# A hybrid decoder layer on eight cores: first key tiles k-major, paired 1 MB weight transfers, and the up-projection's relu and square on ScalarE

## The chip, the cores and the metric

The kernel runs on all 8 NeuronCores of one Trainium2 chip. Each core computes 64 of the 512 tokens of the output; there is no traffic between cores. The metric is the device time of the slowest core in microseconds (us). A profiled execution records one core, here core 3, the slowest.

## The reference

One decoder layer with 2048 channels on a sequence of 512 tokens, all in float32:

```
h = rms_norm(x) ; proj = h @ w_in            # q|k|v, z, a, b, xb, yb, two merge gates
o_gdn = gated_deltanet(conv+silu of q,k,v; decay from a, beta from b; 8 heads of 128) * silu(z)
o_lru = rglru(conv of xb, gates from two block-diagonal products) * gelu(yb)
merged = sigmoid(g1) * (o_gdn @ w_branch_gdn) + sigmoid(g2) * (o_lru @ w_branch_lru)
x = x + merged @ w_out
x = x + relu(rms_norm(x) @ w_up)^2 @ w_down  # 2048 -> 8192 -> 2048
return rms_norm(x)
```

The recurrences (k, v and xb) need all tokens up to a core's own; everything else is wanted for the core's own 64 tokens only.

## The kernel before

**Weights.** All weight matrices except the tiny ones are laid out on the host as one stream of 480 pieces, `w_stream`, each 128 partitions x 1024 floats (512 KB, rows of 4 KB). A piece is two halves of 512 columns. SyncE (its DMA queue is SP's) loads them in order into slots: `w_raw` has RAW = 9 slots; once the last x tile has been multiplied, the activations' memory is free and `w_more` adds MORE = 13. `load(n)` (L507) waits until the slot's previous piece has been split by VectorE, and until piece n - 4 has landed (LAND = 5 semaphores).

**Split.** TensorE multiplies float32 as three products of a rounded high part and a low part. `split(n)` on ScalarE (L920) rounds a piece into `w_hi`, `split(n)` on VectorE (L1177) subtracts and writes `w_lo`. There are SPLIT = 4 buffers; ScalarE and VectorE split LOOK = 3 pieces ahead of TensorE and wait for `piece_done` of the piece that used the buffer.

**Tiles.** "Wide" tiles (k0..k7, v0..v7, x0..x7) have 128 weight columns times all 512 tokens and 16 channel blocks k; each block is three matmuls (L702). A half piece holds four blocks. "Own" tiles (y, z, q, g: gates and queries; l, d: branch projections; o: w_out; u: up-projection, 16 tiles; w: down-projection) have 512 columns for the 64 own tokens, two matmuls per half (L714). PSUM banks 0, 1, 6 serve the tiles in turn; a tile that starts waits for `bank_free` of its bank. Segment 0 holds k0..k3, v0..v3, y0, y1; its first half of the wide halves comes alone, tile by tile.

**Start.** For each channel block, ScalarE writes `act_hi` (L1128, x times the norm's gain, rounded) and the square of x into `sq0`, two buffers (L1132); VectorE writes `act_lo` (L1554). During tile k0 TensorE also adds up the squares: one float32 matmul with `ones` per block into bank B_N (L698), recorded as two passes. x comes in four transfers of 1 MB with pieces 0 and 1 between; the other pieces follow after all of x. From the sum ScalarE makes the root (L926) and VectorE the reciprocal `rstd` (L1206); every wide tile is scaled by `rstd` when it leaves its bank.

**Plan.** `build_schedule` fixes one order of jobs for all engines. Each piece gives ticks (a wide tick is 6 matmuls, cost 1.3; an own half 0.45, roughly us). `put(job, index, base, offsets)` hangs the stages of a job to ticks. A `conv` job (CONV_AT, 11 stages for k tiles) begins at its tile's end: stage 0 scales and frees the bank, stages 0 to 3 are the taps, 4 tanh, 5 the product, 6 the square, 7 a norm matmul (L846), 8 a reciprocal, 9 a scale matmul (L854), 10 the scaling. `invert` and `apply` are the delta rule; a `fold` job ends an own tile: ScalarE copies the bank (L1083, L1085), TensorE folds its two halves (L884), and then, for u tiles, VectorE copies PSUM to `small` (L1537) and multiplies by its relu (L1539), ScalarE rounds (L1120), VectorE subtracts (L1544). SP walks the same plan: it loads up to RAW - 1 pieces ahead of the tick's piece, and also fetches gate weights (L552) and keys and values (L545), for which it waits at their tick.

**Memory.** `before_merge` holds `act_hi` and `act_lo` (64 KB per partition), then the tensors of the convolutions, of the recurrent branch and of the delta rule. `after_merge` lies over the first of these and on: `lru_s`, `mix_l`, `x1`, `w_more`, then `o_s`, `mix`, `u_s`; `h2_s` is in `mlp`.

Of the kernel before, what the change touches and what calls it, by code (L numbers as in the profile page):

```python
# [30 lines left out]
P = 128  # L31
# [43 lines left out]
RAW, SPLIT, LOOK = 9, 4, 3  # L75
LAND = 5
MORE = 13
# [34 lines left out]
WIDE_TICK, OWN_TICK = 1.3, 0.45  # L112

# [22 lines left out]
def build_schedule():  # L136
# [22 lines left out]
    for n, (wide_names, own_names) in enumerate(SEGMENTS):  # L159
        begin = len(halves)  # L160
        wide = [h for word in wide_names.split() for h in halves_of(word)]
        own = [h for word in own_names.split() for h in halves_of(word)]
        if n == 0:

            head = len(wide) // 2
            order = wide[:head] + spread(wide[head:], own)
        else:
            order = spread(wide, own)
        for h in order:
            half(*h)  # L170
        spans.append((begin, len(halves)))
# [40 lines left out]
    def put(job, index, base, offsets):  # L212
        at = base
# [4 lines left out]
        return at  # L218

    merge = first_tick[of_name["d", 0]]  # L220
    for m, (kind, index, _, _, last) in enumerate(tiles):
        end = end_tick[last]
        if m == 0:
            put("norm", 0, end, (0, 6.0))
        if (kind, index) == ("v", 0):
            put("decay", 0, end, (6.0, 8.0, 17.0, 19.0, 22.0, 28.0, 34.0))
        if kind in "kv":
            put("conv", m, end, CONV_AT[kind])
        elif kind == "x":

            assert index == 0 or end >= lru_end, (index, end, lru_end)

            hurry = 0.45 if index == HEADS - 1 else 1.0
            lru_end = put("lru", m, end, [hurry * at for at in LRU_AT])
# [40 lines left out]
FIRST_AHEAD = LAST_WIDE + RAW  # L275


def raw_slots():

    slots, before, holds = [], [], {}  # L280
    for n in range(len(PIECES)):
        slot = n % RAW
        if n >= FIRST_AHEAD:
            turn = (n - FIRST_AHEAD) % (RAW + MORE)
            slot = RAW + turn if turn < MORE else (FIRST_AHEAD + turn - MORE) % RAW
        slots.append(slot)
        before.append(holds.get(slot))
        holds[slot] = n
# [3 lines left out]
RAW_SLOT, RAW_BEFORE = raw_slots()  # L292

# [13 lines left out]
def build_program(nc, x_t, w_stream, w_ab_in, ab_par_in, par_in, conv_par_in, token_mask_in, lru_w_a, lru_w_x, out):  # L307
    ctx = ExitStack()
    with ctx:
# [18 lines left out]
        rstd = sb("rstd", [P, T])  # L328
        r_own = sb("r_own", [P, 2, TO])
# [17 lines left out]
        with ExitStack() as before_merge:  # L347
# [8 lines left out]
            with ExitStack() as both:  # L356
# [11 lines left out]
                with ExitStack() as units:  # L368
# [8 lines left out]
                    attn, qd = [sb(n, [P, GH, TO], where=units) for n in ("attn", "qd")]  # L377
        with ExitStack() as after_merge:

            lru_s = sb("lru_s", [P, HEADS, 2, TO], F32R, after_merge)  # L380
            mix_l = sb("mix_l", [P, KT, TO], where=after_merge)
            x1 = sb("x1", [P, KT, TO], where=after_merge)
            w_more = sb("w_more", [P, MORE, PIECE], where=after_merge)

            o_s = sb("o_s", [P, HEADS, 2, TO], F32R, after_merge)
            mix = sb("mix", [P, 2, FB, TO], where=after_merge)
            u_f = mix
            u_s = sb("u_s", [P, FKT, 2, TO], F32R, after_merge)
        with ExitStack() as mlp:
            h2_s = sb("h2_s", [P, KT, 2, TO], F32R, mlp)  # L390
# [7 lines left out]
        w_loaded = [sem(f"w_loaded{s}") for s in range(LAND)]  # L398
        w_hi_ready = sem("w_hi_ready")
        w_split = [sem(f"w_split{s}") for s in range(LAND)]  # L400
# [4 lines left out]
        x_loaded = [sem(f"x_loaded{t}") for t in range(4)]  # L405
# [61 lines left out]

        def tile_wait(engine, m):
# [37 lines left out]
        def _(sp):  # L506
            def load(n):  # L507
                slot = RAW_SLOT[n]
                if RAW_BEFORE[n] is not None:

                    sp.wait_ge(w_split[RAW_BEFORE[n] % LAND], RAW_BEFORE[n] // LAND + 1)
                elif slot >= RAW:

                    tile_wait(sp, X_TILES[-1])
                if n >= LAND:
# [3 lines left out]
                sp.dma_start(raw(n), w_stream[n]).then_inc(w_loaded[n % LAND], 16)  # L519
# [36 lines left out]
            for t in range(4):  # L556
                ksl = slice(t * KT // 4, (t + 1) * KT // 4)
# [10 lines left out]
            for n, part, jobs in walk():  # L568
                if n is not None and part == 0 and n >= 1:
# [4 lines left out]
                    while loaded <= min(upto, len(PIECES) - 1):  # L574
                        load(loaded)
                        loaded += 1
                for job, index, stage in jobs:
# [79 lines left out]
        def _(pe):  # L657
# [31 lines left out]
            def wide(n, j, q):  # L689
# [15 lines left out]
                return mm  # L705
# [119 lines left out]
            for at, (n, part, jobs) in enumerate(walk()):  # L825
                if n is not None:
                    if part == 0:
                        pe.wait_ge(w_split[n % LAND], n // LAND + 1)
# [82 lines left out]
        def _(act):  # L911
# [3 lines left out]
            def split(n):  # L915
                act.wait_ge(w_loaded[n % LAND], 16 * (n // LAND + 1))
# [5 lines left out]
            def norm(r, s):  # L922
                if s == 0:
                    if r == 0:
                        act.wait_ge(sq0_used, KT)
# [142 lines left out]
            def fold_step(m, s):  # L1068
# [40 lines left out]
                if s == 2 and kind in "ow":  # L1109
# [14 lines left out]
            for k in range(KT):  # L1124
                if k % 4 == 0:
                    act.wait_ge(x_loaded[k // 4], 16)
# [6 lines left out]
                if k < 2 * LOOK and k % 2 == 0:  # L1133
                    split(k // 2)
# [8 lines left out]
            for n, part, jobs in walk():  # L1143
                if n is not None and part == 0 and n + LOOK < len(PIECES):
# [26 lines left out]
        def _(dve):  # L1171
# [3 lines left out]
            def split(n):  # L1175
                dve.wait_ge(w_hi_ready, n + 1)
                tt(w_lo[:, n % SPLIT, :], raw(n), w_hi[:, n % SPLIT, :].bitcast(F32), ALU.subtract)\  # L1177
                    .then_inc(w_split[n % LAND], 1)
# [294 lines left out]
            def fold_step(m, s):  # L1473
# [57 lines left out]
                if s == 1 and kind == "u":  # L1531
                    dve.wait_ge(fold_done, i + 1)
                    if index >= 2:
                        dve.wait_ge(u_hi, index - 1)
                        dve.wait_ge(u_ready, index - 1)
# [14 lines left out]
            for k in range(KT):  # L1550
# [5 lines left out]
                if k < 2 * LOOK and k % 2 == 0:  # L1556
                    split(k // 2)
# [3 lines left out]
            dve.wait_ge(sq0_used, KT)  # L1561
            dve.wait_ge(conv_par_loaded, 16)
            chain.then(nc.vector.memset(xpad_t[0][:, 0:CONV - 1], 0.0))
            for n, part, jobs in walk():
                if n is not None and part == 0 and n + LOOK < len(PIECES):
# [92 lines left out]
```

## Time and profile before

| what | us |
|---|---|
| median of 3 runs | 1201.73 |
| all three | 1201.73, 1226.27, 1201.58 |
| the profiled execution | 1192.94 |
| its span on core 3 (slowest; cores 1181.3 to 1191.0) | 1191.0 |

Busy over the span: TensorE 1030.1 us (86%), VectorE 906.8 (76%), ScalarE 693.7 (58%). The program moves 272 MB per core, 228 GB/s over the span. These are averages over stages with different limits, so the slices and the windows count for more than the totals. The median and the profiled execution differ by about 9 us: sums from the trace are made against the profiled execution.

### The profile page before, as it was taken

To read this page: it belongs to the slowest core of one execution; us is meant where nothing else is said; L and a number is where in the kernel's file an instruction comes from. 1 tells how busy PE (TensorE), PEld (TensorE's weight loads), DVE (VectorE), ACT (ScalarE), POOL (GpSimd) and SP (SyncE) were. 2 spreads that over 40 slices of the span, in tenths; PEclk is the share of its full clock that TensorE was granted. 3 is DMA by queue.
4 is the path that set the end of the run, shared out by engine and by line. 5 is a ranking of instruction groups with operands and counts; after the bars stand their busy time and mean duration, and the time that the engine had idled before them with its cause. 6 is when DMAs were issued, how large, how long until landed. Compare 5 with 4: busy or idle time off the path is not lost.

```text
span 1191.0 us, 13650 instructions; the slowest of 8 cores (1181.3 to 1191.0 us)
## 1 busy us (share of the span) xinstructions
PE 1030.1 (86%) x4774; PEld 772.1 (65%) x4774; DVE 906.8 (76%) x1158; ACT 693.7 (58%) x810; POOL 16.1 (1%) x46
## 2 busy tenths in 40 slices
PE   4999989989989989889987788999888777777777
PEld 2677767877778778777765676676655454444455
DVE  3556598776787679888866778999988787777776
ACT  4645534444334256565446466988867676666664
POOL 2000000000000000000000000000000000000000
PEclk9989999998989989999988798999999999999988
DMA  9433557454736537565626888999999999999994
GB/s 292 135 92 103 192 176 166 141 180 139 189 130 184 152 115 208 170 198 176 177 81 185 255 288 267 332 326 331 323 322 326 316 316 331 334 328 330 334 323 173
DMA packets 93268, 272.00 MB, mean 228 GB/s; under 512 B 11248, under 2 KB 29808, under 8 KB 92688
## 3 DMA queue, kind: packets, MB, share of 16 engines
q1 hardware_dynamic: 91856, 266.87, 71.4%
q0 software_dynamic: 1344, 4.26, 0.9%
q8 instruction: 38, 0.62, 0.2%
q14 instruction: 30, 0.25, 0.1%
HBM read 266.31 MB, written 4.78 MB: 228 GB/s over the span
## 4 chain that ended last, share of the span: by engine, by line
DMA 37%; PE 35%; DVE 17%; ACT 5%; issue 4%; SPq 1%; DVEq 0%; ACTq 0%
DMA w_more<-w_stream_in 20%; DMA w_raw<-w_stream_in 17%; PE ps L702 14%; PE ps L714 7%; PE ps L723 6%; DVE w_lo L1177 6%; ACT w_hi L920 2%; DVE y_t L1186 2%; PE ps L884 1%; PE ps L717 1%; PE ps L810 1%; DVE s_t L1356 1%; PE ps L698 1%; PE ps L854 1%; PE ps L871 1%
## 5 line engine op out<-in xcount | busy, mean ns | idle before, releaser
L1177 DVE TENSOR_TENSOR w_lo<-w_raw,w_hi 128x1024 fp32r<-128x1024 f32 x285 | 344.6, 1222 | 129.6 <-ACT w_hi L920 126.8
L920 ACT ACTIVATE w_hi<-w_raw 128x1024 fp32r<-128x1024 f32 x285 | 296.1, 1054 | 190.1 <-PE ps L714 82.4
L1177 DVE TENSOR_TENSOR w_lo<-w_more,w_hi 128x1024 fp32r<-128x1024 f32 x195 | 234.7, 1223 | 45.7 <-ACT w_hi L920 43.5
L920 ACT ACTIVATE w_hi<-w_more 128x1024 fp32r<-128x1024 f32 x195 | 203.5, 1058 | 69.6 <-DMA w_more<-w_stream_in 54.7
L702 PE MATMUL ps<-act_hi,w_hi 128*128 128x512 f32 x384 | 173.1, 451 | 1.2 <-DVE w_lo L1177 1.2
L702 PE MATMUL ps<-act_hi,w_lo 128*128 128x512 f32 x384 | 155.9, 406 | 0.0
L702 PE MATMUL ps<-act_lo,w_hi 128*128 128x512 f32 x384 | 155.9, 406 | 0.0
L714 PE MATMUL ps<-w_hi,u_s 128*128 128x512 f32 x256 | 115.8, 452 | 38.4 <-DVE w_lo L1177 36.2
L714 PE MATMUL ps<-w_hi,own_s 128*128 128x512 f32 x288 | 128.1, 445 | 11.3 <-DVE w_lo L1177 9.3
L714 PE MATMUL ps<-w_hi,h_s 128*128 128x512 f32 x256 | 112.7, 440 | 18.8 <-DVE w_lo L1177 17.9
L714 PE MATMUL ps<-w_lo,own_s 128*128 128x512 f32 x288 | 116.9, 406 | 0.0
L714 PEld LDWEIGHTS ps<-w_hi,u_s 128*128 128x128 f32 x256 | 50.2, 196 | 88.4 <-DVE w_lo L1177 80.9
L714 PE MATMUL ps<-w_lo,u_s 128*128 128x512 f32 x256 | 104.5, 408 | 0.0
L714 PE MATMUL ps<-w_lo,h_s 128*128 128x512 f32 x256 | 102.6, 401 | 0.0
L702 PEld LDWEIGHTS ps<-act_hi,w_hi 128*128 128x128 f32 x384 | 75.0, 195 | 22.8 <-issue 6.0
L702 PEld LDWEIGHTS ps<-act_lo,w_hi 128*128 128x128 f32 x384 | 75.2, 196 | 20.8 <-issue 6.8
L702 PEld LDWEIGHTS ps<-act_hi,w_lo 128*128 128x128 f32 x384 | 74.8, 195 | 18.2
L714 PEld LDWEIGHTS ps<-w_hi,h_s 128*128 128x128 f32 x256 | 49.4, 193 | 56.0 <-DVE w_lo L1177 48.0
L714 PEld LDWEIGHTS ps<-w_hi,own_s 128*128 128x128 f32 x288 | 56.9, 198 | 36.4 <-DVE w_lo L1177 21.1
L884 PE MATMUL ps<-fold,own_sum 128*128 128x64 f32 x368 | 53.2, 288 | 18.5 <-ACT own_sum L1083 12.4
L884 PEld LDWEIGHTS ps<-fold,own_sum 128*128 128x128 f32 x368 | 49.4, 202 | 28.2 <-ACT own_sum L1083 17.2
L714 PEld LDWEIGHTS ps<-w_lo,own_s 128*128 128x128 f32 x288 | 56.9, 198 | 14.4 <-issue 1.5
(271 smaller groups left out, 1254.0 us busy)
## 6 DMA issues: line engine op xcount, KB each, us to landing
w_raw<-w_stream_in SPq DMA_DIRECT2D x285, 512.0 KB, 6.2
w_more<-w_stream_in SPq DMA_DIRECT2D x195, 512.0 KB, 6.3
x_raw<-x_t_in SPq DMA_DIRECT2D x4, 1024.0 KB, 12.6
kv_scratch<-s_t POOLq DMA_DIRECT2D x16, 256.0 KB, 2.8
g_bc<-gb_scratch SPq DMA_DIRECT2D x8, 256.0 KB, 8.7
b_bc<-gb_scratch SPq DMA_DIRECT2D x8, 256.0 KB, 11.4
ks<-kv_scratch SPq DMA_DIRECT2D x8, 256.0 KB, 2.9
vs<-kv_scratch SPq DMA_DIRECT2D x8, 256.0 KB, 3.3
```

Of the source, the lines that this page charges most:

```text
L698: nc.tensor.matmul(ps[:, B_N, :], ones[:, :], sq0[:, k % 2, :], start=k == 0, stop=k == KT - 1)\
L702: mm = nc.tensor.matmul(ps[:, bank, :], wt[:, n % SPLIT, w], a[:, k, :], start=first and kk == 0 and i == 0, stop=last and kk == WIDE_K - ...
L714: mm = nc.tensor.matmul(ps[:, bank, :], a[:, k0, :, :].rearrange("p s t -> p (s t)"), w, start=first and i == 0, stop=last and i == 1)
L717: mm = nc.tensor.matmul(ps[0:2 * NB, B_N, :], bef_s[:, k0, :, :].rearrange("p s t -> p (s t)"), w, start=first and i == 0, stop=last and i ...
L723: mm = nc.tensor.matmul(out4[:, h, :], lhs[:, h, :], rhs[:, h], start=True, stop=True)
L810: mm = nc.tensor.matmul(ps[0:2 * HEADS, B_N, :], wt[:, w], a[:, k, :], start=k == 0 and j == 0, stop=k == KT - 1 and j == 2)
L854: mm = nc.tensor.matmul(ps[:, B_N, c * P:(c + 1) * P], rs_t[:, c:c + 1].to_broadcast([P, P]), ident[:, :], start=True, stop=True)
L871: nc.tensor.matmul(ps[:, B_N, :], w_gx[:, :], xc[:, :], start=True, stop=True).then_inc(gx_done, 1)
L884: mm = nc.tensor.matmul(ps[:, bank, f * width + n0:(f + 1) * width], own_sum[:, i % 2, f * P:(f + 1) * P], fold[:, :], start=True, stop=True)
L920: run(w_hi[:, n % SPLIT, :], raw(n), ACT.Copy).then_inc(w_hi_ready, 1)
L1177: tt(w_lo[:, n % SPLIT, :], raw(n), w_hi[:, n % SPLIT, :].bitcast(F32), ALU.subtract)\
L1186: tap = stt(out=y, in0=padded[:, at + j:at + j + n], scalar=weight(j), in1=y if j else bias, op0=ALU.mult, op1=ALU.add)
```

## The change

1. In segment 0 the halves of k0, k1 and k2 are sorted by channel block: first blocks 0 to 3 of all three tiles, then 4 to 7, and so on. Six pieces instead of three are split during the start, at blocks 0, 2, 5, 8, 11, 14. Convolutions follow each other at least until the earlier one's stage 5.
2. x comes in five transfers (2, 2, 4, 4, 4 blocks). The squares are added up by VectorE into `sq_sum` (the memory of `rstd`), and one matmul after k0's last block sums over partitions.
3. RAW = 8, MORE = 14. From piece FIRST_AHEAD (158, before 159) on, pieces are loaded in pairs of 1 MB with rows of 8 KB; a pair waits for both slots and for the third group before it. `w_stream` is laid out in pairs, so a single piece is half of each 8 KB row. `w_split` is one semaphore.
4. `mix`, `lru_s`, `mix_l`, `h2_s`, `u_s` move behind `act_lo`; `x1`, `o_s`, `w_more` lie over `act_hi` and `act_lo`.
5. For u tiles relu and square are two ScalarE operations on its own wait for the fold.

```diff
-RAW, SPLIT, LOOK = 9, 4, 3
+RAW, SPLIT, LOOK = 8, 4, 3
+MORE = 14
-MORE = 13
+GROUP, GROUPS_LAND = 2, 4
+FIRST = (("k", 0), ("k", 1), ("k", 2))
+FIRST_SPLITS = {0: 0, 2: 1, 5: 2, 8: 3, 11: 4, 14: 5}
+X_PARTS = (0, 2, 4, 8, 12, 16)
...
-            head = len(wide) // 2
-            order = wide[:head] + spread(wide[head:], own)
+            first = [h for h in wide if h[:2] in FIRST]
+            first.sort(key=lambda h: h[2])
+            wide = [h for h in wide if h[:2] not in FIRST]
+            head = max(0, len(wide) // 2 - len(first) // 2)
+            order = first + wide[:head] + spread(wide[head:], own)
...
-            put("conv", m, end, CONV_AT[kind])
+            conv_read = put("conv", m, max(end, conv_read), CONV_AT[kind])[5]
...
-FIRST_AHEAD = LAST_WIDE + RAW
+FIRST_AHEAD = (LAST_WIDE + RAW) // GROUP * GROUP
...
+            def load_group(n):
+                group = (n - FIRST_AHEAD) // GROUP
+                for at in range(GROUP):
+                    slot_wait(n + at)
+                if group < GROUPS_LAND - 1:
+                    ahead = FIRST_AHEAD - 1
+                    sp.wait_ge(w_loaded[ahead % LAND], 16 * (ahead // LAND + 1))
+                else:
+                    ahead = group - (GROUPS_LAND - 1)
+                    sp.wait_ge(group_loaded[ahead % GROUPS_LAND], 16 * (ahead // GROUPS_LAND + 1))
+                sp.dma_start(raw_group(n), w_stream[n // GROUP]).then_inc(group_loaded[group % GROUPS_LAND], 16)
...
-                        pe.wait_ge(sq0_ready, k + 1)
-                        nc.tensor.matmul(ps[:, B_N, :], ones[:, :], sq0[:, k % 2, :], start=k == 0, stop=k == KT - 1)\
-                            .then_inc(sq0_used, 1)
...
+                    if m == 0 and k == KT - 1:
+                        pe.wait_ge(sq0_used, KT)
+                        nc.tensor.matmul(ps[:, B_N, :], ones[:, :], sq_sum[:, :], start=True, stop=True)\
+                            .then_inc(x_ss_done, 1)
...
+                if s == 1 and kind == "u":
+                    act.wait_ge(fold_done, i + 1)
+                    run(small[:, index % 2], bank4(bank, TO), ACT.Relu).then_inc(bank_free[bank], 1)
+                    if index >= 2:
+                        act.wait_ge(u_hi, index - 1)
+                        act.wait_ge(u_ready, index - 1)
+                    act.wait_ge(bank_free[bank], uses + 1)
+                    run(u_f[:, index % 2], small[:, index % 2], ACT.Square).then_inc(u_f_ready, 1)
...
-                    nc.vector.tensor_copy(small[:, index % 2], bank4(bank, TO)).then_inc(bank_free[bank], 1)
-                    dve.wait_ge(bank_free[bank], uses + 1)
-                    stt(out=u_f[:, index % 2], in0=small[:, index % 2], scalar=0.0, in1=small[:, index % 2],
-                        op0=ALU.max, op1=ALU.mult).then_inc(u_f_ready, 1)
...
+                dve.wait_ge(sq0_ready, k + 1)
+                if k == 0:
+                    nc.vector.tensor_copy(sq_sum[:, :], sq0[:, 0, :]).then_inc(sq0_used, 1)
+                else:
+                    dve.wait_ge(sq0_used, k)
+                    tt(sq_sum[:, :], sq_sum[:, :], sq0[:, k % 2, :], ALU.add).then_inc(sq0_used, 1)
+                if k in FIRST_SPLITS:
+                    split(FIRST_SPLITS[k])
```

## Rows read from the trace of the kernel before

**Rows 1.** The page's busy tenths in 40 slices, DMA engines

```profile
DMA  9433557454736537565626888999999999999994
```

**Rows 2.** Window 63:91, core 3: PE, PEld, DVE, ACT, POOL busy; clock, DMA, GB/s

```profile
63.00:91.00 28.00, 27.90 (x126) 22.70 (x125) 13.15 (x19) 12.43 (x14) 1.23 (x2) 0.92 0.32 95
```

**Rows 3.** The chain that ended last: shares, then start us, us, what

```profile
DMA 37%; PE 35%; DVE 17%; ACT 5%; issue 4%; SPq 1%; DVEq 0%; ACTq 0%
...
737.16 6.55 DMA w_more<-w_stream_in
...
1162.20 6.48 DMA w_more<-w_stream_in
```

**Rows 4.** Windows: the stream on core 3, then the end on cores 4 and 5

```profile
760.00:1160.00 400.00, 325.64 (x1262) 211.74 (x1261) 335.41 (x327) 292.58 (x310) 0.00 (x0) 0.97 1.00 326
...
1166.00:1170.00 4.00, 3.04 (x17) 2.32 (x16) 3.07 (x5) 3.22 (x6) 0.00 (x0) 1.00 1.03 421
...
1166.00:1170.00 4.00, 2.54 (x11) 1.44 (x10) 2.24 (x2) 1.06 (x1) 0.00 (x0) 1.00 0.01 4
```

**Rows 5.** The start: timeline, chain of waits, and one window, core 3

```profile
8.15 1.28 ACT L1128 ACT_TABLE_LOAD   x1 [8.15 <-DMA x_raw<-x_t_in]
12.99 2.04 PE L698 MATMUL ps<-sq,ones 128*128 128x512 f32 x2 [12.99 <-DVE w_lo L1177]
24.33 1.06 ACT L920 ACTIVATE w_hi<-w_raw 128x1024 fp32r<-128x1024 f32 x1 [4.78 <-DMA w_raw<-w_stream_in]
26.57 1.94 PE L698 MATMUL ps<-sq,ones 128*128 128x512 f32 x2 [3.88 <-ACT sq L1132]
...
39.36 0.86 PE ps L698 x2
46.85 1.28 ACT L926
48.87 3.37 DVE rstd L1206
61.36 1.87 PE ps L846 x8
81.30 1.16 PE ps L854 x8
82.46 8.39 PE ps L702 x36
90.85 0.80 PE ps L846 x8
...
28.00:30.00 2.00, 2.00 (x5) 1.32 (x4) 0.93 (x2) 1.50 (x3) 0.00 (x0) 0.50 1.00 360
```

**Rows 6.** Groups of instructions: busy us, mean ns of one

```profile
L1177 DVE TENSOR_TENSOR w_lo<-w_raw,w_hi 128x1024 fp32r<-128x1024 f32 x285 | 344.6, 1222 | 129.6 <-ACT w_hi L920 126.8
L1554 DVE SCALAR_TENSOR_TENSOR act_lo<-x_raw,par,act_hi 128x512 fp32r<-128x512 f32 x16 | 11.8, 749 | 16.8 <-ACT act_hi L1128 16.8
L1403 DVE TENSOR_TENSOR xts<-lt,pairs 128x512 f32<-128x512 f32 x8 | 5.5, 692 | 0.3
```

**Rows 7.** Waits: SP's in the span and in 637:740, ScalarE's in 60:300

```profile
SPq L552 <- PE ps L871: 94.1, 7, 23.7
...
SPq L519 <- DVE w_lo L1177: 24.8, 16, 7.0
...
ACT w_hi L920 <- DMA w_raw<-w_stream_in: 2.2, 1, 2.2
```

**Rows 8.** Two windows of the start on core 3

```profile
6.00:12.00 6.00, 0.00 (x0) 0.00 (x0) 1.09 (x2) 3.84 (x5) 2.17 (x8) 1.00 1.00 306
12.00:18.00 6.00, 5.01 (x11) 3.05 (x12) 3.54 (x5) 4.20 (x8) 0.00 (x0) 1.00 0.99 341
```

**Rows 9.** The up-projection: one window of core 3 and one group

```profile
800.00:981.00 181.00, 149.44 (x602) 100.68 (x601) 158.01 (x166) 136.42 (x150) 0.00 (x0) 0.97 1.00 322
...
L1539 DVE SCALAR_TENSOR_TENSOR mix<-small 128x256 f32<-128x256 f32 x16 | 6.8, 426 | 0.5
```

More of the change, by code:

```diff
@@ L217, in put @@
             plan[at].append((job, index, stage))
-        return at
-    merge = first_tick[of_name["d", 0]]
+            ticks_of.append(at)
+        return ticks_of
+    merge, conv_read = first_tick[of_name["d", 0]], 0
     for m, (kind, index, _, _, last) in enumerate(tiles):
@@ L233, in build_schedule @@
             hurry = 0.45 if index == HEADS - 1 else 1.0
-            lru_end = put("lru", m, end, [hurry * at for at in LRU_AT])
+            lru_end = put("lru", m, end, [hurry * at for at in LRU_AT])[-1]
         else:
@@ L285, in raw_slots @@
             slot = RAW + turn if turn < MORE else (FIRST_AHEAD + turn - MORE) % RAW
+            assert slot % GROUP == n % GROUP
         slots.append(slot)
@@ L398, in build_program @@
         w_loaded = [sem(f"w_loaded{s}") for s in range(LAND)]
+        group_loaded = [sem(f"group_loaded{s}") for s in range(GROUPS_LAND)]
         w_hi_ready = sem("w_hi_ready")
-        w_split = [sem(f"w_split{s}") for s in range(LAND)]
+        w_split = sem("w_split")
         piece_done = [sem(f"piece_done{s}") for s in range(SPLIT)]
@@ L404, in build_program @@
         par_loaded, conv_par_loaded, mask_loaded, ab_par_loaded = sem("par_loaded"), sem("conv_par_loaded"), sem("mask_loaded"), sem("ab_par_loaded")
-        x_loaded = [sem(f"x_loaded{t}") for t in range(4)]
+        x_loaded = [sem(f"x_loaded{t}") for t in range(len(X_PARTS) - 1)]
         x1_loaded, w_ab_loaded = sem("x1_loaded"), sem("w_ab_loaded")
@@ L466, in raw, with raw_group @@
             return w_raw[:, slot, :] if slot < RAW else w_more[:, slot - RAW, :]
+        def raw_group(n):
+            slot = RAW_SLOT[n]
+            return w_raw[:, slot:slot + GROUP, :] if slot < RAW else w_more[:, slot - RAW:slot - RAW + GROUP, :]
         def tile_wait(engine, m):
@@ L506, in _, with slot_wait @@
         def _(sp):
-            def load(n):
[L508 to L514, printed above, removed]
+            def slot_wait(n):
+                if RAW_BEFORE[n] is not None:
+                    sp.wait_ge(w_split, RAW_BEFORE[n] + 1)
+                elif RAW_SLOT[n] >= RAW:
+                    tile_wait(sp, X_TILES[-1])
+            def load(n):
+                slot_wait(n)
                 if n >= LAND:
@@ L555, in _ @@
             sp.dma_start(par[:, :], par_in).then_inc(par_loaded, 16)
-            for t in range(4):
-                ksl = slice(t * KT // 4, (t + 1) * KT // 4)
+            for t in range(len(X_PARTS) - 1):
+                ksl = slice(X_PARTS[t], X_PARTS[t + 1])
                 sp.dma_start(x_raw[:, ksl, :], x_t[:, ksl, :]).then_inc(x_loaded[t], 16)
@@ L1143, in _ @@
             for n, part, jobs in walk():
-                if n is not None and part == 0 and n + LOOK < len(PIECES):
+                if n is not None and part == 0 and len(FIRST_SPLITS) <= n + LOOK < len(PIECES):
                     split(n + LOOK)
@@ L1555, in _ @@
                     in1=act_hi[:, k, :].bitcast(F32), op0=ALU.mult, op1=ALU.subtract).then_inc(act_ready, 1)
-                if k < 2 * LOOK and k % 2 == 0:
-                    split(k // 2)
+                dve.wait_ge(sq0_ready, k + 1)
[4 more added lines that the diff above has]
+                    tt(sq_sum[:, :], sq_sum[:, :], sq0[:, k % 2, :], ALU.add).then_inc(sq0_used, 1)
+                if k in FIRST_SPLITS:
+                    split(FIRST_SPLITS[k])
             dve.wait_ge(w_ab_hi_ready, 1)
@@ L1564, in _ @@
             for n, part, jobs in walk():
-                if n is not None and part == 0 and n + LOOK < len(PIECES):
+                if n is not None and part == 0 and len(FIRST_SPLITS) <= n + LOOK < len(PIECES):
                     split(n + LOOK)
@@ L1616 @@
             part = other.get(kind, w_in)[k0 * P:(k0 + rows) * P, c0:c0 + cols]
-            w_stream[n, :, j * HALF:(j + 1) * HALF] = part.reshape(rows, P, cols).transpose(1, 0, 2).reshape(P, HALF)
+            w_stream[n // GROUP, :, n % GROUP, j * HALF:(j + 1) * HALF] = part.reshape(rows, P, cols).transpose(1, 0, 2).reshape(P, HALF)
     w_ab = np.ascontiguousarray(w_in[:, COL_AB:COL_AB + 2 * HEADS].reshape(KT, P, 2 * HEADS).transpose(1, 0, 2)
```

54 lines of the change are left out of this document (29 added, 25 removed).

## The prediction

> **What bounds the kernel now.** I read the 40 slices first, then the chain that ended last, then the windows of single stretches. In the slices [rows 1] the DMA engines stand mostly at 0.3 to 0.7 from the second slice to the twenty-third and at 0.9 or more from the twenty-fifth to the last but one. In 63:91 TensorE is busy 27.9 of 28 us with DMA at 0.32 [rows 2]. The chain says the same by shares [rows 3]: DMA 37%, TensorE 35%, VectorE 17%. In order of time the chain consists, from 737.16 us on, of 67 links "DMA w_more" or "DMA w_raw", one behind the other, up to 1168.7 [rows 3]. Each link is four pieces (a load waits until the fourth piece before it has landed): 67 x 4 x 0.524 MB in 427 us of links are 329 GB/s. So there are three parts: a start (0 to about 60 us), a part in which the engines' own program order sets the pace, and a stream of weights from 737 us to the end. What is gained ahead of 737 moves the stream forward as a whole, since its buffers are given back by the engines; in the stream only a higher rate helps, no engine work.
>
> What limits the rate: in 760:1160 the DMA share is 1.00 at 326 GB/s [rows 4]. At the very end core 5 has stopped (4 GB/s) and core 4, beside it, gets 421 GB/s with the same 512 KB pieces and 4 KB rows [rows 4]. So the size of a transfer does not hold a core at 326; what it shares with its neighbour does.
>
> **The change part by part.**
>
> *Start, first three key tiles k-major.* Before, each of the 16 channel blocks k of tile k0 costs TensorE one sum-of-squares matmul, 0.86 us on the chain, ahead of its three product matmuls [rows 5]. TensorE begins at 12.99, waits 3.88 us until 26.57 because ScalarE sat until 24.33 for the third weight piece [rows 5], and later waits for the first convolution (chain row at 61.36). It reaches the end of tile k3, the fourth, at 90.85 [rows 5].
> After: the same 192 product matmuls at 0.233 us (8.39/36 [rows 5]) are 44.8 us; one sum matmul 0.86; for k0's norm and scale 0.80 + 1.16 (the rows of later tiles) and a little for the norm of x: 2.2. That is 47.9 us of work. The idle time around it:
> - the start: the first x transfer is 512 KB, not 1 MB. ScalarE's first block waited until 8.15 for 1 MB [rows 5]; half of it is about 2 us earlier, so TensorE begins at 11.
> - the first four blocks arrive at VectorE's pace. VectorE takes over the running sum: per block 0.749 (low half) + 0.692 (an add of 512 columns, from the multiply of that shape [rows 6]) + 1.222 for a split. Block 3 is ready at about 8.5 + 4 x 1.44 + 2 x 1.22 - 0.7 = 16, so 2.7 us are lost.
> - the third piece is still queued behind all of x (4.2 MB) and lands at 24.3 as before. By 23.5 TensorE has used up what is there (42 matmuls); it resumes when VectorE has done that split and block 6, 24.33 + 1.06 + 1.22 + 0.75 = 27.4: 3.9 us idle.
> - from there to block 15 VectorE needs 10 x 1.44 + 3 x 1.22 = 18 us, to 45; TensorE has 102 matmuls, 23.8 us, to 52. TensorE is the later one: about 0.5 us lost.
> - k3 needs k0's bank, which waits for root, reciprocal and scaling (48.87 - 46.85 = 2.0 with its table load, 3.37 [rows 5], and 0.7, against the 5.6 of piece 5): 0.9 us with the issue times.
> - the norm matmul of k0 comes after root, reciprocal and k0's convolution, 2.0 + 3.37 + 9.1 = 14.5 us (the 9.1 from 52.24 to 61.36 [rows 5]); TensorE has 48 matmuls, 11.2 us, and that 0.9 meanwhile: 2.4 idle, against 3.83 before.
> - two or three stretches at half clock (TensorE was at 0.50 in 28:30 after its wait [rows 5]): 4.7 us.
> Sum: 11 + 47.9 + 2.7 + 3.9 + 0.5 + 0.9 + 2.4 + 4.7 = 74.0 us for the end of k3. Before it was 90.85, but with the norm work of k1 done (0.80 + 1.16 [rows 5]), which now comes later: 88.9. Gain 14.9 us. The other end: convolutions of k0, k1, k2 now follow each other 6 plan units apart instead of a tile apart (about 13 us), and VectorE has 5 us of work for each plus 1.2 for a split; if it lags, each of three costs 1 to 2 us, and the gain is 9. If the half clock does not come, it is 18. VectorE was only 13.15 of 28 us busy in 63:91 [rows 2], which is the cover for this; I keep 14.9.
>
> *Seven pieces ahead instead of eight.* w_raw goes from 9 to 8 slots. In the wide part SP stands seven times behind its wait for the gate weights (94.1 us, longest 23.7 [rows 7]) and seven times behind the one for the keys, but those waits end at TensorE's own position in the plan, so the pieces already asked for are what counts: ScalarE splits three ahead, and had five pieces in hand, now four. It waited for a piece once in 60:300, 2.2 us [rows 7], and not at all from 300 to 637. Cost 0.5 us; bounds 0 and, if each of the 14 blocks lets one wait of 2.2 us through, 31 (that is rival D).
>
> *Pairs at the opening of w_more.* Total slots stay 22. In 637:740 SP waited 24.8 us, 16 times, for VectorE to give a slot back [rows 7]; 737.16 is the end of the last such wait. A pair needs two slots free, so the last one comes one split later half of the time: 1.6 us x 0.5 = 0.8; bounds 0 and 3. The ramp (two pieces per piece consumed) is unchanged. Three groups of 1 MB stand in the queue where there were four pieces of 0.5 MB, so no bubble is added.
>
> *Rate of the stream.* 8 KB rows and 1 MB per transfer: the x loads of the start have just this form and are queued without a wait. In 6:12 they ran at 306 GB/s on core 3, in 12:18 at 341 [rows 8]. With 341 for the whole stream it is 432 x (1 - 326/341) = 19 us less, with 306 it would be 28 more. Since the two windows average 324, I take 0. The Trainium skill (DMA: Bandwidth & Descriptors, Rules for kernel authors) asks for at least 1 MiB per DMA for full bandwidth, and its section on the iDMA fabric has about 702 GB/s for load streams on both cores of a pair at 1 MiB per DMA, 351 each; by that the stream would be 432 x (1 - 326/351) = 31 us shorter, an estimate from that page. The trace speaks against it, by core 4's 421 GB/s with small pieces.
>
> *Relu and square on ScalarE.* Moves 16 x (0.42 + 0.426) = 13.5 us from VectorE to ScalarE, between 800 and 981 us. ScalarE is busy 136.4 of 181 there and VectorE 158.0 [rows 9]: after it 150 and 144.5, both under the stream. 0 us. If ScalarE also waits about 1 us per tile for the fold, it is 166 of 181, still under. Were the stream not there, it would gain VectorE time. *Rehomed tensors*: addresses only, since w_more may start at the same event (last x tile done): 0.
>
> Sum: -14.9 + 0.5 + 0.8 = -13.6 us. Against the profiled execution (1192.94, span 1191.0 and 1.9 around it) that is 1179.3, span 1177.4. The median of the runs is 1201.73, 8.8 above the profiled one; I keep that distance: 1188.1 us.
>
> **Rivals.**
> A, the forecast: 1188, between 1182 and 1195. Chance 0.60.
> B, the stream runs faster, as the x loads did in 12:18. Against it: 306 in 6:12, and the neighbour effect [rows 4]. At 341 the time is 1188 - 19 = 1169. 0.12.
> B2, fewer and larger transfers lift the stream well past that, towards the 360 GB/s that 28:30 showed [rows 5]: 432 x (1 - 326/360) = 41 us less, 1147. For it only that window of 2 us. 0.04. The 1 MiB rule of the Trainium skill (DMA: Bandwidth & Descriptors, Rules for kernel authors) would make this rival the outcome, at 1157.
> C, the start does not pay: VectorE, which now adds, splits and runs three convolutions in a row, gives back the gain, or cores wait on each other in the memory. Gain 0 to 5: 1197 to 1203. For it: at the start VectorE's work per block is doubled. Against it: [rows 2]. 0.19.
> D, slower: the shorter look-ahead starves ScalarE's split after each of SP's 14 blocks. Price 14 x the wait; it decides from (24 + 13.6)/14 = 2.7 us per block on, and at 2.9 the time is 1229. For it: SP stands still up to 23.7 us at a time. Against it: one wait of 2.2 us in 577. 0.05.
>
> **How the numbers follow.** About 2% is what a measurement of this kernel can tell from no change, so the borders are 1177.7 and 1225.8. Faster: B, B2 and a thin edge of A, 0.18. Slower: D, 0.05. Same: 0.77. The range leaves out D, B2 and a good half of B: 1174 to 1202, which is 0.82.
>
> **What would show it.** Right: matmuls of the wide kind from about 11 us, idle near 24 to 27, the end of k3 at 74; the chain of waits again all DMA from about 723; 326 to 330 GB/s in the middle of it; no sum matmuls but one. Wrong: a rate over 335 (B); TensorE idle before norm or scale matmuls in 50:100 (C); ScalarE waiting for w_raw between 60 and 630 (D); chain rows of ScalarE in the up-projection (the relu would cost then).

## The result and the profile after

The changed kernel takes 1170.95 us (median of 4 runs, 1169.92 to 1172.32) against 1206.12 for the kernel before in the same session (median of 4): the ratio is 0.9718, 95% interval 0.9651 to 0.9785. It is faster, by more than was forecast: 1188.1, with a range from 1174 to 1202. In some executions the cores of one die hold a lower clock and the time is longer: such runs (here 1226.27 of before and 1172.32) stand in the medians of this text and not in its ratios, and without them the means are 1204.6 and 1170.6. The profiled execution took 1170.48 us, span 1168.5 on core 1; that of before took 1192.94. So the traces differ by 22.5 us, the medians by 35 and those means by 34.

The page of the changed kernel: DMA and traffic by slices, packets, the chain's shares, and the weight transfers (count, KB each, median us from issue to landing).

```profile
DMA  9632758284737448675725797999999999999994
GB/s 262 192 113 65 219 164 224 84 198 116 218 100 209 134 126 217 172 213 157 182 78 151 238 341 249 334 343 339 336 341 333 339 340 333 337 341 338 335 336 165
DMA packets 70224, 271.96 MB, mean 233 GB/s; under 512 B 8688, under 2 KB 27248, under 8 KB 49168
...
PE 34%; DMA 29%; DVE 22%; ACT 8%; issue 6%; SPq 1%; DVEq 0%; ACTq 0%
...
w_more<-w_stream_in SPq DMA_DIRECT2D x105, 1024.0 KB, 9.3
w_raw<-w_stream_in SPq DMA_DIRECT2D x158, 512.0 KB, 7.2
w_raw<-w_stream_in SPq DMA_DIRECT2D x56, 1024.0 KB, 9.3
```

The three parts that [rows 1] and [rows 3] showed are still there: start, a part at the engines' pace, and a stream that fills the queues from the twenty-sixth slice to the last but one. The stream is still the main bound, but it reads 333 to 343 GB/s. Here is the same window of the same length in both traces, before (core 3) and after (core 1): busy us of TensorE, its weight loads, VectorE, ScalarE, GpSimd, then the granted clock, the DMA share and GB/s.

```profile
760.00:1140.00 380.00, 309.92 (x1192) 199.54 (x1191) 320.49 (x313) 278.82 (x295) 0.00 (x0) 0.98 1.00 327
```

```profile
760.00:1140.00 380.00, 313.11 (x1223) 206.54 (x1222) 307.61 (x287) 284.17 (x334) 0.00 (x0) 0.97 1.00 338
```

All eight cores say the same: 327 to 331 GB/s before (median 330), 337 to 340 after (median 339). The DMA share is 1.00 in both; the DMA engines were busy throughout before and are now, and more arrives.

The chain of the changed kernel in order of time, from where it begins to be the stream to where it ends (start us, us, what); it answers to [rows 3].

```profile
733.92 9.52 DMA w_more<-w_stream_in
743.52 9.34 DMA w_raw<-w_stream_in
752.92 8.78 DMA w_more<-w_stream_in
...
793.00 4.61 PE ps L752 x16
...
822.16 1.99 DVE w_lo L1228 x2
824.15 9.36 DMA w_more<-w_stream_in
...
1141.65 10.40 DMA w_more<-w_stream_in
```

A DMA link is now three transfers of 1 MB: 3 x 1.049 MB in 9.3 us are 338 GB/s. But the chain is no longer all DMA. Over 730 to 1150 us, 75% of it is transfers; the rest is mostly VectorE's split (9%), ScalarE's (5%) and TensorE (6%), for in places a transfer was released by a slot that VectorE gave back. SP waited 15.9 us for slots in 760:1140 on core 1, where it had waited 0.6 us on core 3 before, and 322 us for transfers to land. The DMA engines had other transfers in hand meanwhile (share 1.00). So a second limit, the engines' pace in giving slots back, now lies close behind the stream.

The other half lies at the start. Timeline rows of core 1 (start us, us, engine, line, operation, and in brackets the idle time before it and what ended it):

```profile
8.10 1.28 ACT L1179 ACT_TABLE_LOAD   x1 [8.10 <-DMA x_raw<-x_t_in]
13.19 0.77 PE L735 MATMUL ps<-act_hi,w_hi 128*128 128x512 f32 x1 [13.19 <-DVE w_lo L1228]
25.95 1.06 ACT L963 ACTIVATE w_hi<-w_raw 128x1024 fp32r<-128x1024 f32 x1 [7.18 <-DMA w_raw<-w_stream_in]
28.98 0.80 PE L735 MATMUL ps<-act_hi,w_hi 128*128 128x512 f32 x1 [3.46 <-DVE act_lo L1595]
72.94 0.40 PE L735 MATMUL ps<-act_hi,w_lo 128*128 128x512 f32 x1
```

The last of these rows is the 192nd product matmul, so k3 ends at 73.3 us; forecast 74.0, before 90.85 [rows 5].

**A ledger of bytes.** By 760 us the median core of the changed kernel has read 40.4 MB since 600 us, that of before 37.3 (medians of the windows 600:640, 640:700, 700:760: 136, 283.5 and 299.5 GB/s against 79.5, 278 and 290). The 3.1 MB are 9 us of stream; they are what the earlier start has become by then. From 760 to 1140 the 9 GB/s more are 3.4 MB, 10 us. The two halves, 19 us, are most of the 22.5 between the traces.

### The profile page after: what moved, and what is told of

Same layout as the page of the kernel before. It is cut to its first block, busy times and chain, and to the rows that moved or that the text cites. A ratio compares the mean times of both kernels' runs of the same rounds, so it can differ in the third digit from the quotient of the medians.

```text
span 1168.5 us, 13141 instructions; the slowest of 8 cores (1154.8 to 1168.5 us)
## 1 busy us (share of the span) xinstructions
PE 1019.0 (87%) x4744; PEld 770.6 (66%) x4744; DVE 896.6 (77%) x1142; ACT 692.8 (59%) x842; POOL 16.1 (1%) x46
## 4 chain that ended last, share of the span: by engine, by line
PE 34%; DMA 29%; DVE 22%; ACT 8%; issue 6%; SPq 1%; DVEq 0%; ACTq 0%
DMA w_more<-w_stream_in 16%; PE ps L735 14%; DMA w_raw<-w_stream_in 14%; DVE w_lo L1228 9%; PE ps L752 7%; PE ps L761 6%; ACT w_hi L963 4%; DVE y_t L1237 2%; PE ps L922 2%; PE ps L755 1%; PE ps L848 1%; DVE s_t L1407 1%; SPq L591 0%; PE ps L892 0%; PE ps L909 0%
## 5 line engine op out<-in xcount | busy, mean ns | idle before, releaser
L1228 DVE TENSOR_TENSOR w_lo<-w_raw,w_hi 128x1024 fp32r<-128x1024 f32 x270 | 324.2, 1222 | 117.0 <-ACT w_hi L963 114.8
L963 ACT ACTIVATE w_hi<-w_raw 128x1024 fp32r<-128x1024 f32 x270 | 277.4, 1052 | 183.7 <-PE ps L752 71.9
L1228 DVE TENSOR_TENSOR w_lo<-w_more,w_hi 128x1024 fp32r<-128x1024 f32 x210 | 248.8, 1221 | 57.0 <-ACT w_hi L963 56.3
L963 ACT ACTIVATE w_hi<-w_more 128x1024 fp32r<-128x1024 f32 x210 | 214.4, 1054 | 72.7 <-DMA w_more<-w_stream_in 53.3
L735 PE MATMUL ps<-act_hi,w_hi 128*128 128x512 f32 x384 | 170.0, 443 | 17.9 <-DVE w_lo L1228 14.3
L735 PE MATMUL ps<-act_hi,w_lo 128*128 128x512 f32 x384 | 158.8, 414 | 0.0
L735 PE MATMUL ps<-act_lo,w_hi 128*128 128x512 f32 x384 | 158.7, 413 | 0.0
L735 PEld LDWEIGHTS ps<-act_hi,w_hi 128*128 128x128 f32 x384 | 77.1, 201 | 38.0 <-issue 15.6
```

What stands on the lines that cost most here:

```text
L963: run(w_hi[:, n % SPLIT, :], raw(n), ACT.Copy).then_inc(w_hi_ready, 1)
```

## The experiments

Each run is set against the kernel before on its own chip; ratios are given with their 95% interval. "GB/s" is the median over the eight cores in 760:1140, and it is compared across chips, on which the changed kernel itself read 336 to 339.

**What of the stream's form counts.** The kernels of this part keep the new start and change only how the stream is cut. The first reads 1 MB as two rows of 4 KB per partition (w_stream laid out by piece):

```diff
-sp.dma_start(raw_group(n), w_stream[n // GROUP])
+sp.dma_start(raw_group(n), w_stream[n:n + GROUP].rearrange("g p c -> p g c"))
```

> The changed kernel with one edit: the weight stream is laid out piece by piece again, so a 1 MB transfer reads two separate runs of 4 KB per partition instead of one of 8 KB. The changed kernel streams at 339 GB/s (cores 337 to 340) where the one before had 330 (327 to 331), and takes 1171 us. If the length of the rows brought the rate, the stream falls back to 330 and the time rises by 13 us, to 1184. If the size of a transfer or the bytes in flight brought it, the rate stays 337 to 340 and the time 1171.

Ratio 0.9872 [0.9818, 0.9925], 332 GB/s; the window of core 2:

```profile
760.00:1140.00 380.00, 306.63 (x1199) 203.12 (x1199) 302.26 (x280) 279.53 (x329) 0.00 (x0) 0.97 1.00 332
```

This is the first of the two cases expected, in which the length of the rows brought the rate: 1 MB and three transfers in flight bring almost nothing where the rows stay at 4 KB. The rate is the firmer evidence (330 to 333 on all eight cores, against 337 to 340 in the changed kernel); the times behind the ratio spread from 1174.7 to 1186.0 us. The single pieces ahead of the pairs are also read in one piece of memory again, which can only help this kernel.

Single pieces of 512 KB in that same layout, every piece through load(n), four in flight as before; then six (`LAND` 5 -> 7):

```diff
-                    while loaded <= min(upto, FIRST_AHEAD - 1):
+                    while loaded <= min(upto, len(PIECES) - 1):
...
-                    while FIRST_AHEAD <= loaded <= min(upto, len(PIECES) - 1) + 1 - GROUP:
-                        load_group(loaded)
-                        loaded += GROUP
```

> The changed kernel with single 512 KB pieces of 4 KB rows to the end, four of them (2 MB) in flight, as before the change; slots, memory places, start and up-projection as changed. If transfers (rows, size or bytes in flight) brought the rate, it is 330 GB/s and 1184 us. If the rate came from anything else in the change (places of the slots, less VectorE work), it stays at 339 and 1171.

> As the kernel with single pieces, but six pieces (3 MB) may be in flight, as much as three pairs. If the bytes in flight brought the rate, 339 GB/s and 1171 us. If the size of a transfer or its rows did, 330 GB/s and 1184 us.

Measured 0.9902 [0.9881, 0.9923] at 327 GB/s with four, where the interval rests on two runs, and 0.9847 [0.9795, 0.9899] at 330.5 with six. Two more in flight give 3.5 GB/s, not 9. The new places of the slots give nothing to the rate either.

Two transfers of 1 MB in flight in place of three (`GROUPS_LAND` 4 -> 3), rows of 8 KB:

> The changed kernel with only two pairs (2 MB) in flight instead of three, rows of 8 KB and 1 MB each kept. If bytes in flight brought the rate, it falls to 330 GB/s or below, 1184 us. If rows or size did, 339 GB/s and 1171 us.

It came out slower than the kernel before, 1.0174 [1.0125, 1.0223], at 308 GB/s. Window 760:1140 of core 2, columns as above:

```profile
760.00:1140.00 380.00, 290.86 (x1088) 197.04 (x1088) 273.63 (x253) 253.63 (x301) 0.00 (x0) 0.92 0.93 302
```

The DMA share is 0.93 where every other kernel of this part has 0.99 or 1.00. SP waited 339 us of this window for a transfer to land and 4.5 us for a slot (core 2), so the DMA engines stand idle for want of the next issue. The same 2 MB in flight as four singles gave 327. So bytes in flight alone do not decide: the number of transfers counts beside them.

Then the same addresses as the changed kernel, but in 512 KB: each transfer reads one half of each 8 KB row, four in flight.

```diff
-sp.dma_start(raw_group(n), w_stream[n // GROUP])
+sp.dma_start(raw(n), w_stream[n // GROUP, :, n % GROUP, :])
```

> The changed kernel, but every weight transfer is 512 KB, four in flight: it reads one half (4 KB) of each 8 KB row of the paired layout, so the same addresses are read by twice as many transfers. Theory R (what counts is that one transfer reads 8 KB of a row in one piece): the stream falls back to the 327 GB/s of the single transfers with 4 KB rows, and the time to about 1172 + 432 x (337/327 - 1) = 1185, 1182 to 1190. Theory L (what counts is where the data lie): it stays at 336 to 338 GB/s and at 1170 to 1174.

1.0065 [1.0036, 1.0093], 316.5 GB/s; core 2:

```profile
760.00:1140.00 380.00, 308.11 (x1153) 204.79 (x1151) 297.61 (x271) 278.51 (x317) 0.00 (x0) 0.93 0.99 318
```

Theory L falls: where the data lie does nothing for the rate unless one transfer takes the 8 KB together. Theory R has the sign, but the rate fell further than the 327 it gave: rows of 4 KB with a gap of 4 KB behind each are slower than rows of 4 KB without one.

The changed kernel itself reads that way up to piece 157, since a single piece is half of each 8 KB row. Window 24:36, in which both kernels load single pieces with full queues, before (core 3) and after (core 1):

```profile
24.00:36.00 12.00, 9.43 (x25) 5.56 (x26) 6.24 (x8) 9.31 (x15) 0.00 (x0) 0.86 0.99 323
```

```profile
24.00:36.00 12.00, 8.54 (x26) 6.32 (x25) 8.97 (x13) 9.79 (x16) 0.00 (x0) 0.72 0.99 255
```

The medians of the cores are 322.5 before, 266.5 after, and 319 in the kernel with 1 MB of two 4 KB rows, whose pieces lie each in one place. Here it costs little: that kernel reaches the end of k3 at 72.3 us (median core), the changed one at 71.1 to 73.9 in its three traces.

Four transfers in flight (`GROUPS_LAND` 5), once alone and once with a control beside it:

> The changed kernel with four 1 MB transfers in flight in place of three. Two in flight moved 308 GB/s and three 337 to 339. Theory F (the bytes in flight still hold the stream): a further rise, to 341 or more, and 5 us or more off the control's 1172, to 1167 or less. Theory S (three are enough and what two cores share holds it): 336 to 340 GB/s and 1169 to 1175; a slot comes free one transfer later than it could be asked for, so nothing is gained.

> The changed kernel again, as the control of this call: ratio 0.971 to 0.976, 336 to 339 GB/s, whatever the chip.

> Four 1 MB transfers in flight, beside the control. The rate read 341 against 337 to 339; if that is the bytes in flight, 432 x (1 - 338/341) = 3.8 us less than the control; if it is chance, the two stand within 2 us.

First 0.9773 [0.9757, 0.979] at 340.5 GB/s; then 0.9755 [0.9734, 0.9776] at 338.5, beside the control's 0.9756 [0.9738, 0.9774] at 339. Theory S: three are enough, and beyond them the bytes in flight give nothing.

And transfers of 2 MB with rows of 16 KB, two in flight:

```diff
-MORE = 14
-GROUP, GROUPS_LAND = 2, 4
+MORE = 12
+GROUP, GROUPS_LAND = 4, 3
```

> The changed kernel with transfers of 2 MB (four pieces, rows of 16 KB per partition), two in flight, and 20 slots in place of 22. Theory R (the row that one transfer reads carries the rate, and 4 MB in flight are enough): 341 to 350 GB/s in 760:1140 and 1160 to 1168 where the control is at 1172. Theory N (what counts is the number of transfers in flight: two of 1 MB gave 308): 308 to 325 GB/s and 1185 to 1215. Theory S (8 KB and 3 MB are all that there is to have): 336 to 341 and 1170 to 1176.

0.9842 [0.9822, 0.9862], some 10 us slower than the control, yet at 340.5 GB/s. No theory had both. The stream itself is as fast as with 8 KB rows, and two in flight are enough when each is 2 MB; the time is lost ahead of it. Windows 640:700 and 760:1140 of core 2:

```profile
640.00:700.00 60.00, 42.37 (x247) 35.82 (x248) 42.36 (x64) 31.68 (x41) 0.00 (x0) 0.79 0.73 242
760.00:1140.00 380.00, 309.66 (x1219) 203.55 (x1218) 302.31 (x285) 279.56 (x332) 0.00 (x0) 0.98 1.00 343
```

From 600 to 760 the median core reads 37.6 MB against the control's 40.8: 3.2 MB, or 9 us. A transfer there needs four free slots of 20 before it can start, and SP waits for slots 60 us in that stretch against the control's 44 (core 2). Which of the two does it, groups of four or two slots fewer, was not taken apart.

**Why the row counts.** In the traces each row travels as one packet, so the page of before counts 93268 packets and that of after 70224. In 760:1140 a packet of 4 KB occupies its DMA engine for 197 ns on average before, and one of 8 KB for 386 ns after (median core). Two of the first are 395 ns for the same 8 KB, 2.4% more; the rates differ by 2.7%. A packet of 16 KB takes 768 ns, as much as two of 8 KB, which fits the missing further gain, and the half rows take 204 ns. The runs do not show what makes the longer packet cheaper.

**Start and stream taken apart.** The changed kernel as control, and its start undone (tile by tile, 1 MB first part of x, a sum matmul per block on TensorE, 3 early splits):

```diff
-FIRST = (("k", 0), ("k", 1), ("k", 2))
-FIRST_SPLITS = {0: 0, 2: 1, 5: 2, 8: 3, 11: 4, 14: 5}
-X_PARTS = (0, 2, 4, 8, 12, 16)
+FIRST = ()
+FIRST_SPLITS = {0: 0, 2: 1, 4: 2}
+X_PARTS = (0, 4, 8, 12, 16)
```

> The changed kernel itself, unchanged, beside the next three on the same chip, since chips differ by some us. 339 GB/s in 760:1140 on the median core, the last product matmul of the wide tiles at 622 us, some 25 to 34 us below the kernel before.

> The changed kernel with the old start: k0, k1, k2 tile by tile, x in four transfers, three pieces split early, sums of squares on TensorE. My sum gave the start 14.9 us, and the last wide matmul moved by 13 in the traces. If the start is worth that and reaches the end whole, this is 13 to 15 us slower than the control, with the stream still at 339 GB/s. Rival: the stream hides part of the start, and it is under 8 us slower.

Control 1172.0 us, 0.9733 [0.9712, 0.9755], 336 GB/s; old start 1187.4, 0.9866 [0.985, 0.9883], with 335 GB/s in the stream. The start is worth 15.4 us, just above the 13 to 15 expected, and all that is not the start 16.3 (1203.71 to 1187.4). The fourth corner, old start with 1 MB transfers of two 4 KB rows:

> The changed kernel with its start undone and its 1 MB transfers reading two rows of 4 KB per partition. If start and row length are the whole gain, this is as fast as the kernel before: ratio 0.995 to 1.003, 330 to 332 GB/s. If the size of 1 MB, the rehomed tensors or ScalarE's relu and square give something by themselves, it is 3 us or more faster (0.997 or less, below the interval's reach).

0.9963 [0.9949, 0.9976], 332 GB/s: size, 3 MB in flight, ScalarE's work and the rehomed tensors together give 4.4 us, more than nothing. Together (the 1 is the kernel before, with its relu and its places):

| ratio to before, same chip | 512 KB, rows of 4 KB | 1 MB, rows of 4 KB | 1 MB, rows of 8 KB |
|---|---|---|---|
| old start | 1 | 0.9963 | 0.9866 |
| new start | 0.9902 | 0.9872 | 0.9733, 0.9756 |

Down a column is the start: 0.9 to 1.3%, 11 to 16 us. From the second column to the third is the row alone: 1.0 to 1.4%, 12 to 17 us. From the first to the second, 0.3 to 0.4%. The upper row carries this best, as its intervals are about 0.15% wide to each side; that of 0.9872 is 0.5%.

**Inside the start.** Keeping the k-major order, the sums of squares go back to TensorE:

```diff
+nc.tensor.matmul(ps[:, B_N, :], ones[:, :], sq0[:, k % 2, :], start=k == 0, stop=k == KT - 1)
...
-nc.tensor.matmul(ps[:, B_N, :], ones[:, :], sq_sum[:, :], start=True, stop=True)
...
-tt(sq_sum[:, :], sq_sum[:, :], sq0[:, k % 2, :], ALU.add)
```

> The changed kernel with the tiles k-major and x in five transfers, but the sums of squares on TensorE again (16 matmuls of 0.86 us, 15 of them extra: 12.9 us of TensorE work). If the order of the tiles alone made the gain because TensorE was waiting for x, 0 to 4 us slower than the control. If TensorE is the later one through the whole start, the full 12.9 us less about 4 us of idle time that they can fill: 9 us slower.

1180.16 us, 0.9804 [0.9787, 0.9822], 8.2 us over the control, as "TensorE is the later one" has it. The 192nd product matmul of core 1 in this kernel, then in the control:

```profile
81.20 0.40 PE L738 MATMUL ps<-act_hi,w_lo 128*128 128x512 f32 x1
```

```profile
72.66 0.40 PE L735 MATMUL ps<-act_hi,w_lo 128*128 128x512 f32 x1
```

8.5 us there, 8.2 at the end: what the start gains is kept through the whole kernel, and half of what it gains is this one edit.

The third piece asked for before the last parts of x (`if t < 2` -> `if t < 3` behind each part of x), alone and with four in flight:

> The changed kernel with the third piece of weights asked for right behind the third part of x rather than behind all of x. In the changed kernel TensorE stands from 25.4 to 28.98 for that piece, whose split begins at 25.95. Theory W (the third piece ends that wait): it lands some 4 us earlier, the wait goes, and the 3.5 us are kept to the end: 1168 to 1170. Theory X (the rest of x, of which every product needs a part, is then late by the same 1.5 us of transfer): 1171 to 1173.

> Four transfers in flight and the early third piece together. If either gives anything it is kept: the lower of the two, or their sum (1165 to 1169 when both pay); no change, 1170 to 1174, if theories S and X hold.

0.9752 [0.9733, 0.9771] and 0.9743 [0.9725, 0.9761]. With the early piece alone ScalarE splits the third piece from 18.45 us on (core 1), and with four in flight alone, on the same chip, from 24.93. It now waits for the next piece, until 28.72. Row of its timeline:

```profile
28.72 1.06 ACT L963 ACTIVATE w_hi<-w_raw 128x1024 fp32r<-128x1024 f32 x1 [5.65 <-DMA w_raw<-w_stream_in]
```

But TensorE does not wait for that one. Its waits for `act_lo` in 12:75 on core 1 (us in total, times, longest), first with four in flight alone, then with the early piece alone, on the same chip:

```profile
PE ps L735 <- DVE act_lo L1595: 4.0, 3, 3.4
```

```profile
PE ps L735 <- DVE act_lo L1595: 0.6, 2, 0.3
```

The median core ends k3 at 71.7 us with four in flight alone, at 68.3 with the early piece and at 67.7 with both; its last wide matmul moves from 619.9 to 615.9. "Four in flight" and "both" differ by this one edit and ran on one chip: 0.9773 against 0.9743, or 3.6 us, which is what theory W asked for (3.5). With four runs of each and intervals that just touch, the gain is likely and not settled. Against the controls of other chips (0.9733, 0.9756) nothing can be told.

**ScalarE's relu and square.** Put back on VectorE:

```diff
-run(small[:, index % 2], bank4(bank, TO), ACT.Relu)
-run(u_f[:, index % 2], small[:, index % 2], ACT.Square)
+nc.vector.tensor_copy(small[:, index % 2], bank4(bank, TO))
+stt(out=u_f[:, index % 2], in0=small[:, index % 2], scalar=0.0, in1=small[:, index % 2], op0=ALU.max, op1=ALU.mult)
```

> The changed kernel with relu and square of the up-projection on VectorE again. My prediction: no difference (under 2 us), because the stream of weights is the bound there. Rival: ScalarE's or VectorE's load matters for the stream, and the rate in 760:1140 or the time moves by more than 3 us.

0.9737 [0.9709, 0.9764] against 0.9733: no difference that the interval, some 3 us to each side, could show.

## Why the prediction was wrong

**The start was right in size, and partly by luck in its steps.** Forecast -14.9 us; undone, it costs 15.4 (in the traces the last wide matmul of the median core moves from 635 to 622 us). End of k3: 74.0 forecast, 73.3 measured. Resume after the third piece: 27.4 forecast, 28.98 measured, since that piece lands 1.6 us later than before, not at the same time; the idle time is 3.5 where 3.9 was forecast. TensorE's beginning was forecast at 11 and is at 11.6 to 13.3 by core (12.6 to 13.8 before): halving the first transfer brings about 1 us, not 2, probably since it shares the queues with what is issued behind it. TensorE's waits up to 75 us on core 1:

```profile
PE ps L735 <- DVE w_lo L1228: 13.2, 1, 13.2
PE ps L735 <- DVE act_lo L1595: 3.5, 1, 3.5
PE ps L884 <- ACT th_t L1019: 1.6, 1, 1.6
```

These are 18.3 us where the forecast had 21.4 (11 + 2.7 + 3.9 + 0.5 + 0.9 + 2.4): the late beginning seems to have swallowed the 2.7 for the first blocks. Work and half clock took 55.0 us where 52.6 were forecast. The two errors offset each other, so that the sum is better than its terms. VectorE's running sum did not become the bound: VectorE works on it without a gap from 27.0 to 44.3 (forecast 45), and TensorE does not wait for it again. In the convolutions that follow, the window 52:74 of core 1 has:

```profile
52.00:74.00 22.00, 20.37 (x92) 16.44 (x91) 18.24 (x24) 10.17 (x14) 0.69 (x1) 0.92 0.30 87
```

TensorE is busy 20.4 of 22 us, VectorE 18.2. Rival C is out, though VectorE has less room than [rows 2] suggested.

The half clock came about as costed: after its wait TensorE runs at 0.50 of full speed again, as in [rows 5]. The clock of core 1 is 0.62 over 27:36 and 0.72 over 64:70, which is about 10 us at 0.50, 5 us lost against 4.7 forecast. It does not come everywhere: on chip 5 two cores of the control held 1.00 all through 12:74 and ended k3 at 69.6 and 69.8, three held 0.92 and ended it at 73.3 to 73.7.

```profile
28.00:30.00 2.00, 1.02 (x3) 0.83 (x3) 2.00 (x4) 2.00 (x5) 0.00 (x0) 0.50 1.02 242
```

**Seven pieces ahead cost little, but more than forecast.** ScalarE's waits for `w_raw` in 60:630 on core 1 (us in total, times, longest):

```profile
ACT w_hi L963 <- DMA w_raw<-w_stream_in: 13.6, 7, 4.4
```

That is more than the one wait of [rows 7]; on the median core it is 11.2 us, against 2.8 before. The gain is 88.9 - 73.3 = 15.6 us at k3 and 13 at the last wide matmul; the 2.6 between them may have gone into such waits, against 0.5 forecast, which was not tried by itself. Rival D's 2.7 us in each of 14 blocks is far off.

**Relu, square and rehoming at 0.** The window that answers to [rows 9]:

```profile
800.00:981.00 181.00, 153.39 (x601) 104.52 (x600) 148.24 (x137) 144.43 (x180) 0.00 (x0) 0.95 1.00 338
```

VectorE is busy 148.2 and ScalarE 144.4 us (forecast 144.5 and 150), both under the stream, and moving the work back changed nothing measurable. One sign that the prediction named for being wrong did appear: the relu, `ACT small L1163`, stands on the chain in the up-projection, with 0.6% of 730 to 1150 us. It does not bring the cost that the sign was to stand for. The chain was also to be all DMA from about 723 and is not. Of the rehomed tensors alone there was no run; they are inside the 4.4 us of the fourth corner.

**The step that failed is the rate of the stream, taken as 0.** The prediction drew "the size of a transfer does not hold a core at 326; what it shares with its neighbour does" from core 4's 421 GB/s beside a core that had stopped [rows 4], and averaged 306 and 341 of [rows 8] to 324. The first treats two causes as one or the other. A neighbour does limit a core, but core 4's 421 says only what 4 KB rows get without one; it says nothing on how much two sharing cores get with longer rows. And the two windows are not of "just this form": pieces 0 and 1 stand between the x transfers, and in 6:12 31% of the bytes came in packets of 4 KB (median core of before). The changed kernel's own start again shows more than 326 beside a neighbour:

```profile
10.00:25.00 15.00, 11.71 (x41) 8.95 (x42) 9.78 (x14) 8.42 (x14) 0.00 (x0) 1.00 1.01 340
```

But such a window gives the direction and not the size. It reads 330 to 345 by core here, 324 to 334 before, 320 to 326 in the run with 2 MB transfers, whose stream moved 340.5, and 344 to 352 in the run with two in flight, whose stream moved 308. The 341 of 12:18 in [rows 8] was the highest of eight cores (328 to 341), so that its nearness to the stream's 339 is in part chance. By the medians over the cores the missing term is 432 x (1 - 330/339) = -11.5 us. With it the forecast for the profiled execution would have been 1192.94 - 13.6 - 11.5 = 1167.8, against 1170.48 measured. Rival B had the mechanism, at -19 because it started from core 3's 326, and only 0.12 of the chance.

**The size of a transfer.** The runs give 332 GB/s for 1 MB with rows of 4 KB, 336 to 339 for 1 MB with rows of 8 KB, and 308 for the same with two in flight. In these runs the size by itself is not what pays. The Trainium skill (DMA: Bandwidth & Descriptors, Rules for kernel authors) asks for 1 MiB or more per DMA. The runs agree with that in direction, and only with rows of 8 KB and three in flight. The 1157 that the prediction put beside the rule came from its estimate of 351 GB/s; the highest median of a run here is 340.5.

**The 8.8 us between profile and median did not carry.** The profiled execution of before lay below its other runs; that of after is in the middle of its own (1170.48 among 1169.92 to 1172.32). On later chips the pair stood 31.7 and 30.0 us apart by the medians (1203.71 and 1172.0, 1196.67 and 1166.7) and some 32 and 29 by the ratios, where the traces have 22.5. With both terms, 1201.73 - 25.1 is 1176.6; the 6 us down to 1171 are a difference between the runs of before and its one trace, for which there is no run. It stays open.

## What to carry to other kernels

When two neighbouring cores are both bound by their loads, look at the length of the row that one transfer reads per partition and at how many transfers are in flight, and not at the size alone; here 8 KB and three of 1 MB were enough. What is read in halves of such rows pays for it, so lay out each part as it will be read. A window that already has the form which the change introduces tells in which direction its rate will move; look at all cores and at what else the window carries before taking its size. A core running alone shows what the neighbour costs, never what a form costs beside a neighbour. And what a start gains was kept to the very end of this kernel, whose last stage is a stream, where an engine's saved work gave nothing that could be measured.

## What the runs showed of the hardware that was not expected

- Two transfers of 1 MB in flight per core moved 308 GB/s (DMA share 0.93), four of 512 KB 327 (the kernel before, on another chip, 330), three of 1 MB 336 to 339, four of 1 MB 338.5 to 340.5, two of 2 MB 340.5. The rows were 8 KB, 4 KB, 8 KB, 8 KB and 16 KB.
- Halves of 8 KB rows (4 KB read, 4 KB skipped) moved 316.5 GB/s, rows of 4 KB lying one behind the other 327, both with 512 KB and four in flight. In the start (24:36, median core) it is 266.5 after against 322.5 before.
- A packet occupied its DMA engine for 197 ns at 4 KB, 386 at 8 KB and 768 at 16 KB (means in 760:1140, with both neighbours streaming).
- A first transfer of half the size landed at 5.9 to 8.4 us by core, where the full one landed at 7.7 to 9.0 (the two profiled executions).
